# Two last down units of a gated feed-forward multiplied bank pair by bank pair, and the embedding's parts in another buffer

**Profiler page.** How to read it: one execution, slowest core, us unless ns; L and a number is a source line. 1 busy time by engine, 2 the same in 40 slices (tenths; PEclk the granted TensorE clock), 3 DMA queues, 4 the chain that set the end, 5 groups by cost and what they waited for, 6 DMA issues and landing times.

```text
span 1754.6 us, 37767 instructions
## 1 busy us (share of the span) xinstructions
PE 1694.4 (97%) x14502; PEld 1571.6 (90%) x14502; DVE 1290.4 (74%) x2137; ACT 997.5 (57%) x1562; POOL 3.0 (0%) x9
## 2 busy tenths in 40 slices
PE   7999999999999999999999999989999999899998
PEld 6999899889999989999988999989999998798887
DVE  6777867658777887777768777877788775566776
ACT  5544655445544564445555544568887885344444
POOL 0000000000000000000000000000000000000000
PEclk9999989899999999999989999999999999999999
DMA  6555543115555456554425655445555550055554
GB/s 228 191 189 186 161 132 109 62 35 177 192 190 190 158 168 191 180 183 165 145 73 174 192 189 191 158 160 188 176 183 185 179 169 4 21 175 174 188 188 144
DMA packets 75865, 278.24 MB, mean 159 GB/s; under 512 B 8433, under 2 KB 8689, under 8 KB 75249
## 3 DMA queue, kind: packets, MB, share of 16 engines
q1 hardware_dynamic: 75168, 273.58, 47.7%
q0 software_dynamic: 592, 3.15, 0.5%
HBM read 274.59 MB, written 2.10 MB: 158 GB/s over the span
## 4 chain that ended last, share of the span: by engine, by line
PE 83%; DVE 8%; ACT 7%; issue 2%; DMA 0%; SPq 0%; DVEq 0%; ACTq 0%
PE ps L475 81%; DVE w_lo L464 2%; ACT w_hi L456 2%; PE ps L2467 1%; DVE rstd L607 1%; DVE x L941 1%; DVE h L568 1%; ACT L2792 0%; ACT L2776 0%; DVE arena L909 0%; DMA x<-x_t 0%; DVE arena L913 0%; ACT h L560 0%; DVE arena L654 0%; DVE arena L602 0%
## 5 line engine op out<-in xcount | busy, mean ns | idle before, releaser
L475 PE MATMUL ps<-h,w_hi 128*128 128x256 f32 (+1 forms) x3380 | 732.7, 307 | 0.0
L464 DVE TENSOR_TENSOR w_lo<-raw,w_hi 128x1024 fp32r<-128x1024 f32 x514 | 621.3, 1215 | 87.7 <-ACT w_hi L456 69.1
L456 ACT ACTIVATE w_hi<-raw 128x1024 fp32r<-128x1024 f32 x514 | 539.4, 1052 | 222.0 <-PE ps L475 200.6
L475 PE MATMUL ps<-h,w_lo 128*128 128x256 f32 x2026 | 582.9, 288 | 21.0 <-DVE w_lo L464 13.8
L475 PEld LDWEIGHTS ps<-h,w_hi 128*128 128x128 f32 x3380 | 552.2, 192 | 28.2
L475 PEld LDWEIGHTS ps<-h,w_lo 128*128 128x128 f32 x2026 | 388.6, 192 | 27.7 <-DVE w_lo L464 12.2
L475 PE MATMUL ps<-h_of_feed_forward,w_hi 128*128 128x512 f32 (+1 forms) x1088 | 351.4, 374 | 0.0
L475 PE MATMUL ps<-h_of_feed_forward,w_lo 128*128 128x256 f32 x1000 | 278.4, 281 | 0.8 <-issue 0.6
L894 ACT ACTIVATE arena<-ps 128x256 f32<-128x256 f32 x208 | 79.7, 385 | 269.3 <-PE ps L475 269.3
L475 PEld LDWEIGHTS ps<-h_of_feed_forward,w_hi 128*128 128x128 f32 x1088 | 198.1, 188 | 36.4
L475 PE MATMUL ps<-a_hi,w_lo 128*128 128x256 f32 x776 | 218.0, 281 | 4.6 <-DVE a_lo L929 4.6
(11 more groups left out here) (354 smaller groups left out, 1449.8 us busy)
## 6 DMA issues: line engine op xcount, KB each, us to landing
raw<-weights SPq DMA_DIRECT2D x514, 512.0 KB, 3.4
con<-shape_constants SPq DMA_DIRECT2D x1, 1618.0 KB, 10.6
x<-x_t SPq DMA_DIRECT2D x1, 1024.0 KB, 5.4
stored<-x POOLq DMA_DIRECT2D x1, 1024.0 KB, 4.8
x<-stored POOLq DMA_DIRECT2D x1, 1024.0 KB, 8.0
out_t<-arena SPq DMA_DIRECT2D x4, 256.0 KB, 2.1
arena<-p_t POOLq DMA_DIRECT2D x2, 256.0 KB, 3.6
arena<-final_gain POOLq DMA_DIRECT2D x1, 512.0 KB, 4.6
```

Source lines behind the costliest of these rows:

```text
L456: A.activation(w_hi[:, u % RING, 0:n], raw[:, u % RING, 0:n], ACT.Copy).then_inc(s_hi, 1)
L464: V.tensor_tensor(w_lo[:, u % RING, 0:n], raw[:, u % RING, 0:n], f(w_hi[:, u % RING, 0:n]), SUB)\
L475: return TE.matmul(o, lhsT, rhs, start=start, stop=stop, skip_group_check=True)
```

**Timings so far.**

| what | value |
|---|---|
| time, median of 3 runs | 1758.43 us (1750.75 to 1760.58) |
| the profiled execution's own time | 1756.41 us |
| its span | 1754.6 us |
| TensorE busy | 1694.4 us, 97% |
| VectorE busy | 1290.4 us, 74% |
| ScalarE busy | 997.5 us, 57% |
| TensorE's share of the chain that ended last | 83% |

**Reference program.**

```python
def swiglu(h, w_gu, w_down):
    g, u = jnp.split(h @ w_gu, 2, axis=-1)
    return (jax.nn.silu(g) * u) @ w_down
...
        x = x + 0.5 * swiglu(rms_norm(x, ln_ffn1[i]), ffn1_w_gu[i], ffn1_w_down[i])
        h = rms_norm(x, ln_mix[i])
...
        x = x + 0.5 * swiglu(rms_norm(x, ln_ffn2[i]), ffn2_w_gu[i], ffn2_w_down[i])
        gate = jax.nn.sigmoid(rms_norm(x, ln_ple[i]) @ ple_w_gate[i])
        x = x + gate * (p[i] @ ple_w_in[i])
```

**Modification.** In a gated feed-forward, the up units of the last column now stand ahead of the down unit of the column 19. Down units 20 and 21 are multiplied together at the end: both for one pair of output tiles (one bank), then both for the next. The embedding input's high and low parts, for which two of the activation's buffers were used, go into the second h buffer, and wait for the last up unit and no longer for a down unit. The programs of ScalarE and of VectorE for the feed-forward are the same, but for the positions of the units.

```diff
     if not gated:
         out[-4], out[-3] = out[-3], out[-4]
+    else:
+        out[-5], out[-4], out[-3] = out[-4], out[-3], out[-5]
...
             def up(self, j):
-                if not self.gated and j == self.n - 1:
-                    return self.u0 + 2 * self.n - 4
+                if j == self.n - 1:
+                    return self.u0 + self.per * self.n - self.per - 2
                 return self.u0 + (self.per * j - 1 if j else 0)
 
             def down(self, j):
-                if not self.gated and j == self.n - 3:
-                    return self.u0 + 2 * self.n - 3
+                if j == self.n - 3:
+                    return self.u0 + self.per * self.n - 3
...
+            def feature_down(u, j, m, first, stop):
+
+                return wmm(ps[:, m // 2, m % 2 * T:m % 2 * T + T], u, m, a_hi[:, j % f_.bufs, :],
+                           a_lo[:, j % f_.bufs, :], first, stop)
+
+            def last_features_down():
+
+                for b in range(4):
+                    for j in (f_.n - 2, f_.n - 1):
+                        if b == 0:
+                            pe.wait_ge(s_act, count(f_, j, None))
+                            pe.wait_ge(s_lo, nth(f_.down(j)))
+                        for m in (2 * b, 2 * b + 1):
+                            last = feature_down(f_.down(j), j, m, False, j == f_.n - 1)
+                        if b == 3:
+                            last.then_inc(s_prod, 1)
+                        elif j == f_.n - 1:
+                            last.then_inc(s_pair, 1)
...
                 for m in range(KT):
 
-                    first = j == 0 and m % 2 == 0
-                    last = wmm(ps[:, m // 2, m % 2 * T:m % 2 * T + T], u, m, a_hi[:, j % f_.bufs, :],
-                               a_lo[:, j % f_.bufs, :], first, j == f_.n - 1)
-                    if j == f_.n - 1 and m % 2 and m < KT - 1:
-                        last.then_inc(s_pair, 1)
+                    last = feature_down(u, j, m, j == 0 and m % 2 == 0, False)
                 last.then_inc(s_prod, 1)
...
-                if f_.gated:
-                    down(j - 1, i)
-                elif j == f_.n - 1:
+                if j == f_.n - 1:
                     down(j - 2, i)
-                    last_tokens_down()
+                    if f_.gated:
+                        last_features_down()
+                    else:
+                        last_tokens_down()
                 elif j < f_.n - 2:
                     down(j - 1, i)
             turns(pe, f_, "pe", body)
-            if f_.gated:
-                down(f_.n - 1, None)
...
-                dve.wait_ge(s_prod, nth(before.down(before.n - 2)))
-            cut(a_hi[:, 0:3:2, :], a_lo[:, 0:3:2, :], pin).then_inc(s_p, 1)
+                dve.wait_ge(s_prod, nth(before.up(before.n - 1) + 1))
+            cut(h_two[:, 0:2, 0, :], h_two[:, 0:2, 1, :], pin).then_inc(s_p, 1)
...
                         last = wmm(ps[:, m // 2, m % 2 * T:m % 2 * T + T], u, (m % 4) * 2 + k,
-                                   a_hi[:, 2 * k, :], a_lo[:, 2 * k, :], k == 0, k == 1)
+                                   h_two[:, k, 0, :], h_two[:, k, 1, :], k == 0, k == 1)
```

**Outcome.** The kernel needs nearly the same time, 0.34% more.

| | before | changed kernel |
|---|---|---|
| time, median of 19 runs each | 1757.3 us (1750.75 to 1760.58) | 1763.54 us (1759.81 to 1765.47) |
| ratio, with 95% interval | | 1.0034 [1.0026, 1.0042] |
| span of the profiled execution | 1754.6 us | 1763.6 us |
| TensorE busy | 1694.4 us | 1697.2 us |
| VectorE, ScalarE busy | 1290.4, 997.5 us | 1290.7, 995.2 us |

The changed kernel is slower by 0.34%, about 6 us (4.6 to 7.4 by the interval). The busy times are the same within 3 us, so most of the added time is waiting, not work.

What follows compares the result with a forecast made beforehand. TensorE was taken as the bound where the change acts, with little idle time to win. Sum: 2 x 1.8 + 2 x 1.0 = 5.6 us, giving 1764 us, 0.3% more; range 1756 to 1770.

Steps and rivals of the forecast that it cites:

- two costs: At each feed-forward's end: TensorE's 1.1 us stall for the last activation, and roundings starting after the end; 5.6 us in all.
- The stall: After the last up unit: activation ready after 4.6 us, needed after 2.8 + 0.7 us; TensorE stalls 1.1 us, before 0.1.
- The late slot: ScalarE's split waits for the first last unit, ending 0.7 us early, not 2.8; roundings start after the end, not 1.1 before.
- 1.8 us at even and odd: Ahead of even and odd: 1.8 us added on the path to the norm's folded squares, at each of the two.
- 1.0 us at the embedding stages: Ahead of the two embedding stages: 1.0 us each on the wait for the fold, the roundings being covered by input products.
- the earlier updates of x and the freed buffer: At the feed-forward's end: earlier residual updates (0.69 us each) and the freed buffer give nothing back, since ScalarE is late.
- The late roundings: Eight roundings (3.32 us) start after the feed-forward's end; ahead of the embedding stages the input products cover them.

**Why the prediction was right.**

The time was forecast at 1764 us, 0.3% more, from two costs of multiplying the last two down units bank pair by bank pair. It came to 1763.54 us, ratio 1.0034 [1.0026, 1.0042]. That the two times agree within 0.5 us is in part luck: the forecast added 5.6 us to 1758.43 us, the median of three runs, and the median of 19 is 1757.3 us. The figures to compare are 5.6 us and the 6.0 us [4.6, 7.4] of the ratio. What one kernel's time gives back against another's is likewise taken from the ratios below, times 1757 us.

**The main cause is the pairing.** With the pairing undone and everything else of the change kept, the kernel took 1753.65 us, ratio 0.9984: 8.8 us less than the changed kernel by the ratios. With the embedding's other buffer alone it took 1756.35 us, ratio 0.9999 [0.9989, 1.0008]: no difference from the kernel before.

**The stall.** The prediction put the last activation 4.6 us after the last up unit, and TensorE's need for it 3.5 us after it. At the end of the first feed-forward the changed kernel's split that waits for that unit starts at 194.08 us and the activation ends at 198.55, 4.5 us later, and TensorE stands idle for 1.10 us. Its waits for the activation went from 6 with 6.0 us to 10 with 10.0 us, one more at the end of each of the four feed-forwards. The reason is ScalarE's order: a weight split whose slot is now freed one unit later, by the last up unit itself, stands ahead of the Silu and the copy that the activation needs. With three banks of the first unit ahead of the second unit, so that the activation is needed 1.4 us later and the slot is freed as late as in the changed kernel, the stall was gone and the kernel took 1757.85 us, ratio 1.0002. That gives back 5.6 us of the 8.8; on the trace the four stalls put TensorE back by 1.37 us each, 5.5 us in all.

**The late slot.** The prediction had the roundings for the next stage start after TensorE's end, not 1.1 us before it, because the split ahead of them waits for the first of the two units, which the pairing ends 0.7 us before the second. They started at 204.12, and the last product had started at 203.49; the split had waited 5.21 us. TensorE then idled 1.40 us for the first roundings ahead of even, and the same ahead of odd. With the slot released two banks earlier and the stall kept, the roundings came 1.5 us earlier and the kernel took 1756.52 us, ratio 1.0004: 5.3 us of the 8.8.

**The sizes.** The prediction gave 1.8 us at even and odd and 1.0 us at the embedding stages, on the path to the fold of the squares, VectorE's first step of the next norm. The traces show the fold 1.7 and 1.6 us later, and 0.9 us twice: 5.1 us in sum where 5.6 was forecast and 6.0 was measured. At even and odd the path is another than the forecast's: in the kernel before TensorE waited 0.74 and 0.81 us for the fold before it could sum the squares, and in the changed kernel it does not wait for it at all, because it is late by itself. It starts the sums 1.9 us later at even and 3.0 us later at odd, where its granted clock was 0.50 from 822.2 to 825.4 us. At the embedding stages the wait for the fold did not grow (2.38 and 2.29 us before, 2.12 and 2.19 us after): TensorE and the fold came late together.

**What it did not see.** It judged the change as one and said that the earlier updates of x and the freed buffer give nothing back. That holds for the buffer by itself. But the order of the units, up units ahead of a down unit, run with the other buffer, makes the last activation earlier against TensorE's end and is worth 2.8 us [0.5, 4.9]; the pairing spent that and 6 us more. So the 1.0 us at the embedding stages came out by two misses that cancel, which is luck: with the pairing undone the fold comes 1.8 us earlier there, and the new order had already brought it 0.9 us ahead of the kernel before. The late roundings, which the next stage's input products were to cover, do reach the fold there: with the stall gone and the slot late it came 0.4 us later than with the pairing undone.

**What stays open.** The shares of the two costs don't add up in the measured times: taking away either one alone gave back 5.6 and 5.3 us of 8.8, so the times do not say which is larger. On the traces they nearly add up, and the stall is the larger: by the start of TensorE's sums 5.55 and 3.59 us, together 9.14, where undoing the pairing gives 8.95 (by the folds 5.5 and 1.9 us, together 7.4, where it gives 7.3). About 1.1 us of the 3.59 is the stretch at the lower clock at odd. The kernel in which the slot was released earlier ran at a higher granted clock, a mean of 0.987 over its runs against 0.985 for the kernel before and the changed kernel, which could explain its time; that is argued and was not isolated, and why the clock was higher is not known.

**What to carry to other kernels.**

When two units of work are interleaved to finish early parts sooner, both of their ring slots come free at the very end: look at what stands in program order behind the next load or split of those slots. Here it was the next stage's roundings, which the interleaving was to feed. And interleaving two units of four pieces each needs the second unit's input three pieces earlier, 2.1 us of the 2.8 us that a unit takes, so the slack of that input has to be read from the trace first; when the second unit started three pieces behind the first and not one, the stall was gone at the ends of all four feed-forwards.

**What the runs showed of the hardware.**

The granted clock fell in places that differ between executions of nearly the same stretch. This is the timeline of TensorE ahead of the second embedding stage, in the kernel before: the norm's sums, after a wait.

```profile
1124.24 1.99 PE L475 MATMUL ps<-arena,con 128*128 128x256 f32 x8 [2.29 <-DVE arena L602]
```

In the changed kernel, after about the same wait:

```profile
1129.10 3.67 PE L477 MATMUL ps<-arena,con 128*128 128x256 f32 x8 [2.19 <-DVE arena L604]
```

The stretches around them (us of the stretch, its length, each engine's busy us with its instructions, then the granted clock, the DMA share and GB/s), in the kernel before:

```profile
1122.00:1126.00 4.00, 1.76 (x9) 1.58 (x9) 3.64 (x4) 3.43 (x5) 0.00 (x0) 1.00 0.40 130
```

and in the changed kernel:

```profile
1126.00:1130.00 4.00, 1.80 (x10) 1.43 (x9) 2.67 (x3) 3.97 (x5) 0.00 (x0) 0.91 0.36 115
1130.00:1134.00 4.00, 4.00 (x19) 3.45 (x18) 3.04 (x3) 2.37 (x4) 0.00 (x0) 0.67 0.35 118
```

The same sums took 1.99 us at the full clock, the level of 2.4 GHz, and 3.67 us where it was granted at half, 1.2 GHz, for most of them. TensorE had been idle for 2.29 and 2.19 us before them, so the idle time alone does not tell whether the clock falls. In the traces of the six kernels (the two above and four variants measured beside them) these sums ran at the lower level, in whole or in part, at four of the eight embedding ends with an idle time of 2.1 to 2.4 us before them, and at none of the four with 1.7 us. The Trainium skill (TensorE: Matmul & The Clock Gate, section "What's actually happening") has just these two levels; the records here agree, with 0.5 and 1.0 as the only values granted.

This makes a single profiled execution a poor measure of a change of 0.3%: the spans of the two profiles differ by 9.0 us (1763.6 and 1754.6), while the medians differ by 6.2 us and the folds by 5.1 us.
